# Inverting the chunk blocks of an RWKV-7 scan: masks moved to GpSimd, inverse and transpose written whole

## The chip, the cores and the metric

The kernel runs on one core of a Trainium2 chip. The metric is the device time of one execution in microseconds (us). Engines are named as in the profile: PE is TensorE, DVE is VectorE, ACT is ScalarE, POOL is GpSimd, SP is the sync engine.

## The reference

Two layers of a diffusion trunk over 512 latent and 256 context tokens, width 1024. A layer is a SwiGLU half step, a mixing step of four head groups side by side (latent attention, RWKV-7, neighbourhood attention, grouped-query attention), an output projection and a second SwiGLU half step. Only the RWKV-7 group bears on the change. For four heads of size 64 and for both directions it runs the recurrence

```python
def step(S, inp):
    r_t, w_t, k_t, v_t, kk_t, a_t = inp
    sa = jnp.einsum('bhij,bhj->bhi', S, kk_t)
    S = (S * w_t[:, :, None, :] - sa[..., None] * (kk_t * a_t)[:, :, None, :]
         + v_t[..., None] * k_t[:, :, None, :])
    return S, jnp.einsum('bhij,bhj->bhi', S, r_t)
```

over the context tokens first and, from that state, over the latent tokens. Everything is in float32.

## The kernel before

The kernel goes through the stages of a layer one after the other; each is a block in which every engine has its own instruction list, written out by hand and tied together by counting semaphores, and no stage begins before the last has ended. The recurrent stage is `rwkv` (from line 1656). It computes the recurrence in chunks of 64 tokens (`CH`). There are 12 chunks (`NCH`), two heads are worked on at a time, and so a round has 24 triangular matrices of 64x64: 12 units (`UNITS`) with two partition halves each (`hr(0)`, `hr(1)`). Four rounds (`ROUNDS`) are the two pairs of heads times the two directions.

A round on PE (from line 1929): two of four transposes to natural order (`turn`, line 1893), the first step of the inversion with the other two transposes between its groups, the low-rank products for the gates of the next round (`low_rank`, line 1879), the product of scores and values (line 1961), the inversion, the product of the inverse with `a_mv` (line 1986), the chunk products (lines 1997 to 2014) and the loop over the 12 chunk states (lines 2016 to 2044), into which the score tiles of the next round (`score_tile`, line 1902) are woven.

The inversion doubles the size of the inverted blocks in six levels (`LEVELS`), from blocks of 2 to one of 64. It keeps the inverse (`x_inv`) and its transpose (`xt_inv`), and works on the 12 units in three groups of four (`GROUPS`, `UG`). At a level from 1 to 5 PE multiplies the scores with the inverse so far, one group after the other, into the PSUM banks 6 and 7 in turn (line 1947). DVE multiplies each with the level's mask into `lx` (line 2118), which leaves the blocks of this level. Then PE forms both updates (lines 1976 and 1979), and DVE subtracts them from `x_inv` and `xt_inv` (lines 2128 and 2130). The last level makes the transpose alone. At level 0 the scores are turned with an identity (line 1947 as well) and DVE makes both first inverses by masks and by adding the identity (lines 2107 to 2112). A group's products wait for its `x_inv` and for the bank, a group's updates for its `lx`:

```python
for b in range(2):
    pe.matmul(ps[hr(b), g, o], xt_inv[hr(b), n, :], lx[hr(b), n, :], start=True, stop=True)
for b in range(2):
    mm = pe.matmul(ps[hr(b), 3 + g, o], lx[hr(b), n, :], xt_inv[hr(b), n, :], start=True, stop=True)
```

Both halves b read and write their own partitions, so a matmul uses the quarter (0, 0) or (1, 1) of the array. A float32 matmul of this kind leaves two records in the trace.

ACT in a round: the two tanh of the next round's gates and three affine operations on them (`gate_tanhs`, lines 1791 to 1802), the copy of the product of scores and values into `a_mv` (`copy_mv`, line 1782), for which PE waits ahead of the updates of level 1, then the exponentials of the next round (`decays`, lines 1817 to 1824), the copies `neg_w` of the product (line 1854), the chunk states (line 1863) and the copies of the transposes (line 1837). DVE, beside the inversion, sums the next round's decays by a scan in level 2 (`sum_decays`, line 1676), masks the score tiles (`mask_scores`, line 2093) and adds a round's outputs (lines 2157 to 2160) ahead of the next round's first step; PE waits for that sum ahead of the low-rank products. POOL makes the next round's features (`feature_products`, lines 1689 to 1711; in round 0 their last part, `first_ends`, lines 1748 to 1752).

## Time and profile before

| what | value |
|---|---|
| median of three runs | 3526.77 us (3523.99 to 3528.69) |
| profiled execution, first to last instruction (its span) | 3521.7 us |
| mean granted clock of TensorE | 0.987 |
| PE busy | 3358.1 us, 95% of the span |
| DVE busy | 1861.6 us, 53% |
| ACT busy | 1165.4 us, 33% |
| POOL busy | 422.0 us, 12% |

The profile gives the profiled execution's span and no other time of it; the times of the three runs hold what lies around the span as well. An engine's busy time counts its instructions and not its waits. Matmuls overlap each other and their ends are modelled, so a busy PE is not one at its peak. PEld is PE's weight load. In the timeline an entry joins instructions of one kind in a row, "x" is their number, and the bracket is the idle time of the engine before them and what ended it. The granted clock is a share of full speed.

### The profile page before, as it was taken

The page shows a single profiled execution, that of the slowest core. Times are in us where ns is not written, and L with a number is a line of the kernel's source. Part 1 is how long each engine was busy: PE and PEld are TensorE (multiplying, and loading weights), DVE is VectorE, ACT ScalarE, POOL GpSimd, SP SyncE. Part 2 cuts the span into 40 slices and gives each one's busy share as a digit, 9 for nine tenths or more (in the row PEclk, how much of TensorE's full clock was granted, in tenths as well). Part 3 has the DMA queues.
Part 4 walks back from the last instruction along what each step waited for, and adds up shares of the span by engine and source line. Part 5 has one row for each costly group of instructions (what it writes and reads, how often), then busy time and mean ns, then how long its engine had stood idle before and what let it go on. Part 6 is the DMA issues. An engine that isn't in the chain of part 4 may idle for free. (4 is left out here: it accounts for less than half of the span.)

```text
span 3521.7 us, 68997 instructions
## 1 busy us (share of the span) xinstructions
PE 3358.1 (95%) x28748; PEld 2883.8 (82%) x28748; DVE 1861.6 (53%) x2801; ACT 1165.4 (33%) x1778; POOL 422.0 (12%) x286
## 2 busy tenths in 40 slices
PE   7999999999978899999999999999999978899999
PEld 5888888885668878888888888888885668789897
DVE  4552554665765555544555552554644765555353
ACT  3321322226643233312223321222226632244231
POOL 2000002005222210000011000002004333020000
PEclk9999999999999999999999999999999999999999
DMA  5231222440000012222222221221430000022222
GB/s 207 89 103 64 89 92 70 137 155 31 2 18 3 3 55 89 95 84 82 91 82 68 96 95 67 95 93 55 146 113 31 2 18 3 15 84 92 93 90 95
DMA packets 68277, 263.47 MB, mean 75 GB/s; under 512 B 7552, under 2 KB 8704, under 8 KB 67456
## 3 DMA queue, kind: packets, MB, share of 16 engines
q1 hardware_dynamic: 67664, 256.95, 21.4%
q10 hardware_dynamic: 432, 3.88, 0.3%
q8 instruction: 142, 2.33, 0.3%
q14 instruction: 39, 0.32, 0.0%
HBM read 258.70 MB, written 2.10 MB: 74 GB/s over the span
## 5 line engine op out<-in xcount | busy, mean ns | idle before, releaser
L240 PE MATMUL ps<-hn_hi,w_hi 128*128 128x512 f32 (+1 forms) x3520 | 871.4, 328 | 16.3 <-DVE hn_lo L446 6.1
L240 PE MATMUL ps<-hn_hi,w_lo 128*128 128x512 f32 (+1 forms) x3520 | 871.9, 329 | 0.0
L240 PE MATMUL ps<-hn_lo,w_hi 128*128 128x512 f32 (+1 forms) x3520 | 867.6, 328 | 0.0
L217 ACT ACTIVATE w_hi<-raw 128x1024 fp32r<-128x1024 f32 (+1 forms) x300 | 338.6, 1129 | 1373.7 <-PE ps L240 1216.1
L222 DVE TENSOR_TENSOR w_lo<-raw,w_hi 128x1024 fp32r<-128x1024 f32 (+1 forms) x300 | 396.7, 1322 | 486.8 <-ACT w_hi L217 479.2
L240 PEld LDWEIGHTS ps<-hn_hi,w_hi 128*128 128x128 f32 x3520 | 546.6, 189 | 83.8 <-issue 17.6
L240 PEld LDWEIGHTS ps<-hn_lo,w_hi 128*128 128x128 f32 x3520 | 547.3, 190 | 61.3
L240 PEld LDWEIGHTS ps<-hn_hi,w_lo 128*128 128x128 f32 x3520 | 543.4, 189 | 61.0
L240 PE MATMUL ps<-g_hi,w_hi 128*128 128x512 f32 (+1 forms) x1424 | 398.5, 347 | 6.8 <-DVE g_lo L880 6.8
L240 PE MATMUL ps<-g_lo,w_hi 128*128 128x512 f32 (+1 forms) x1424 | 404.3, 351 | 0.0
L240 PE MATMUL ps<-g_hi,w_lo 128*128 128x512 f32 (+1 forms) x1424 | 398.8, 348 | 0.0
L240 PEld LDWEIGHTS ps<-g_hi,w_hi 128*128 128x128 f32 x1424 | 225.4, 188 | 44.5 <-DVE w_lo L222 7.2
L240 PEld LDWEIGHTS ps<-g_hi,w_lo 128*128 128x128 f32 x1424 | 228.9, 189 | 39.7
L240 PEld LDWEIGHTS ps<-g_lo,w_hi 128*128 128x128 f32 x1424 | 226.8, 189 | 34.7
L486 POOL TENSOR_TENSOR out_sb<-h 128x768 f32<-128x768 f32 x5 | 7.3, 1467 | 1663.5 <-DVE h L519 1663.5
L633 DVE TENSOR_TENSOR out_sb<-ps,rstd 128x770 f32<-128x770 f32 (+1 forms) x88 | 78.6, 894 | 239.8 <-PE ps L240 214.7
L643 DVE TENSOR_TENSOR out_sb<-ps,rstd 128x770 f32<-128x770 f32 (+1 forms) x88 | 78.6, 893 | 184.4 <-PE ps L240 184.4
L593 ACT ACTIVATE g_hi<-out_sb 128x768 f32 (+3 forms) x88 | 69.9, 794 | 211.0 <-DVE out_sb L649 211.0
L287 DVE SCALAR_TENSOR_TENSOR ps<-w_mod_one,cond_rows 128x1024 f32<-128x1024 f32 x109 | 133.6, 1226 | 10.8 <-DMA w_mod_one<-wmod 10.8
L287 DVE SCALAR_TENSOR_TENSOR w_mod_one<-w_mod_one,cond_rows 128x1024 f32<-128x1024 f32 x109 | 132.9, 1219 | 0.0
L654 DVE TENSOR_TENSOR g_lo<-out_sb,g_hi 128x768 f32 (+3 forms) x88 | 78.5, 892 | 93.4 <-ACT g_hi L593 93.4
L446 DVE SCALAR_TENSOR_TENSOR hn_lo<-h,moda,hn_hi (+1 forms) x88 | 92.6, 1094 | 51.4 <-ACT hn_hi L437 51.3
(276 smaller groups left out, 4238.0 us busy)
## 6 DMA issues: line engine op xcount, KB each, us to landing
raw<-wgu SPq DMA_DIRECT2D x176, 512.0 KB, 3.6
w_mod_one<-wmod SPq DMA_DIRECT2D x109, 512.0 KB, 3.5
raw<-wdn SPq DMA_DIRECT2D x64, 704.0 KB, 4.0
raw<-win SPq DMA_DIRECT2D x44, 512.0 KB, 5.0
w_mod_two<-wmod SPq DMA_DIRECT2D x19, 512.0 KB, 5.6
w_mod_first<-wmod_first SPq DMA_DIRECT2D x4, 2048.0 KB, 22.6
raw<-wout SPq DMA_DIRECT2D x16, 512.0 KB, 3.5
h<-xT ACTq DMA_DIRECT2D x1, 3072.0 KB, 9.8
```

What stands on the lines that cost most here:

```text
L217: act.activation(w_hi[s][:, 0:kt, :].rearrange("p k n -> p (k n)"), raw[s][:, 0:kt * P], ACT.Copy).then_inc(hi_ready[s].sem, 1)
L222: dve.tensor_tensor(w_lo[s][:, 0:kt, :].rearrange("p k n -> p (k n)"), raw[s][:, 0:kt * P], w_hi[s][:, 0:kt, :].rearrange("p k n -> p (k n ...
L240: mm = pe.matmul(out[:, o:o + b - a], w[:, k, :], m[:, k, a:b], start=(k == 0 and w is w_hi[s] and m is mov_hi), stop=(k == kt - 1 and w i ...
L287: mm = dve.scalar_tensor_tensor(out=products if w else ps[:, 4:7:2, :], in0=products, scalar=1.0, in1=cond_rows[:, w, :].rearrange("p (a b ...
L446: mm = dve.scalar_tensor_tensor(out=hn_lo[:, bass.ds(tile, 1), span].rearrange("p a t -> p (a t)"), in0=h[:, bass.ds(tile, 1), span].rearr ...
L486: pool.tensor_tensor(sum_sq[:, 0:NT], hv, hv, ALU.mult).then_inc(sq_summed.sem, 1)
L593: act.activation(g_hi[:, bass.ds(i, 1), 0:nt].rearrange("p a t -> p (a t)"), glu[:, 0:nt], ACT.Copy).then_inc(g_hi_ready.sem, 1)
L633: dve.tensor_tensor(slot_like(gate, nt), slot_all(0, nt), slot_like(rstd, nt), ALU.mult).then_inc(gate_scaled.sem, 1)
L643: dve.tensor_tensor(slot_like(glu, nt), slot_all(1, nt), slot_like(rstd, nt), ALU.mult).then_inc(up_scaled.sem, 1)
L654: dve.tensor_tensor(g_lo[:, bass.ds(i, 1), 0:nt].rearrange("p a t -> p (a t)"), glu[:, 0:nt], g_hi[:, bass.ds(i, 1), 0:nt].rearrange("p a ...
```

## The change

Only the recurrent stage is touched. GpSimd multiplies the raw scores with the mask of every level and group ahead of time (`step_blocks`) into six new tiles `step_lo`, in rounds 1 to 3 group by group after the features of that round. PE multiplies these instead of the raw scores, and writes the result to the opposite half. VectorE subtracts it from the identity, and PE then makes the new inverse and the new transpose whole and no longer an update; the inverse goes to one half and the transpose to the other. VectorE copies the inverse out of PSUM and ScalarE the transpose (`transposes_out`). The first step makes both from the masked scores, in banks 6 and 7 together, and VectorE adds the identity. In the two rounds of the backward direction the transpose of v is not made again. ScalarE's gate operations and exponentials are spread between the levels (`gate_decay`, `gate_rate` and `gate_key` are the three affine operations, `decays_to` the first two exponentials, `growth` the third and `decays_on` the last two), and the sum of a round's outputs moves behind the next round's first step. In the diff, cut and with less indentation:

```diff
+step_lo = [at(f"step_lo{i}", [P, UNITS, CH], R_W + k * TOK) for i, k in enumerate((8, 4, 5, 6, 7))]
...
+def step_blocks(pool, r, li, g):
+    d = ROUNDS[r][1]
+    mask = masks[:, d, 5:6, :] if li == 0 else masks[:, 1 - d, 5 + li:6 + li, :]
+    pool.wait_ge(wkv_masked.sem, wkv_masked.at(r * NTT + 2 * g + 2))
+    pool.tensor_tensor(step_lo[li][:, of_group(g), :], sc[:, of_group(g), 0, :], mask.broadcast_to([P, UG, CH]),
+                       ALU.mult).then_inc(lo_masked.sem, 1)
 def first_ends(pool, link):
     c3 = lambda x: x[:, :].rearrange("p (a b) -> p a b", b=CH)
...
     pool.wait_ge(features.sem, features.at(1))
     pool.tensor_tensor(c3(f[5]), total, c3(f[3]), ALU.subtract).then_inc(rest_ready.sem, 1)
     link(pool.tensor_copy(kd_sum[0][:, :], f[1][:, :]))
+    step_blocks(pool, 0, 0, 0)
     pool.wait_ge(exps_out.sem, exps_out.at(4))
     link(pool.tensor_tensor(bk_end[:, 1, :], bk_end[:, 0, :], f[1][:, :], ALU.mult))
+    for g in range(1, GROUPS):
+        step_blocks(pool, 0, 0, g)
     pool.tensor_tensor(bk_end[:, 0, :], bk_end[:, 0, :], f[2][:, :], ALU.mult).then_inc(features_end.sem, 1)
+    for li in range(1, LEVELS):
+        for g in range(GROUPS):
+            step_blocks(pool, 0, li, g)
+TURNED = [range(0 if d == 0 else 1, 4) for _, d in ROUNDS]
...
+def masked_until(r, li, g):
+    return r * MASK_OPS + (li * GROUPS + g if r == 0 else g * LEVELS + li) + 1
+first_step = [ps[:, 6 + k, 0:UG * CH].rearrange("p (a b) -> p a b", b=CH) for k in range(2)]
...
+    def transposes_out(r, li):
+        for g in range(GROUPS):
+            act.wait_ge(step_ready.sem, step_ready.at(r * STEPS + GROUPS * (li - 1) + g + 1))
+            act.activation(xt_inv[:, of_group(g), :],
+                           ps[:, 3 + g, 0:UG * CH].rearrange("p (a b) -> p a b", b=CH),
+                           ACT.Copy).then_inc(xt_ready.sem, 1)
     gate_tanhs(0)
...
+    decays_on(0)
     copy_natural(0)
     for r, (hp, d) in enumerate(ROUNDS):
+        more = r + 1 < len(ROUNDS)
+        if more:
             gate_tanhs(r + 1)
         copy_mv(r)
-        if r + 1 < len(ROUNDS):
-            decays(r + 1)
+        if more:
+            gate_decay(r + 1)
+        transposes_out(r, 1)
+        if more:
+            gate_rate(r + 1)
+        transposes_out(r, 2)
+        if more:
+            gate_key(r + 1)
+        transposes_out(r, 3)
+        transposes_out(r, 4)
+        if more:
+            decays_to(r + 1)
+        transposes_out(r, 5)
+        if more:
+            growth(r + 1)
         for g in range(GROUPS):
             act.wait_ge(w_ready.sem, w_ready.at(GROUPS * r + g + 1))
...
+        if more:
+            decays_on(r + 1)
         act.wait_ge(chunk_ready.sem, chunk_ready.at(2 * r + 1))
...
         hp, d = ROUNDS[r]
-        for i in range(2):
-            q = slice(64 * i + 32 * d, 64 * i + 32 * d + 32)
-            for a, e in spans:
+        for a, e in spans:
+            for i in range(2):
+                q = slice(64 * i + 32 * d, 64 * i + 32 * d + 32)
                 mm = pe.matmul(slots[i][:, a:e], lora[q, hp * P:(hp + 1) * P], u[q, U_WA, a:e],
                                start=True, stop=True)
-            mm.then_inc(lora_ready.sem, 1)
+                if e == NT:
+                    mm.then_inc(lora_ready.sem, 1)
...
-        for i in range(2):
+        for i in range(TURNED[r][0], 2):
             turn(r, i)
         pe.wait_ge(wkv_masked.sem, wkv_masked.at((r + 1) * NTT))
-        X0, M0, S0 = r * GROUPS * LEVELS, r * GROUPS * (LEVELS - 1), r * GROUPS * (LEVELS - 1)
-        for li in range(LEVELS):
+        for g in range(GROUPS):
+            pe.wait_ge(lo_masked.sem, lo_masked.at(masked_until(r, 0, g)))
+            if g >= 1:
+                pe.wait_ge(x_ready.sem, x_ready.at(r * STEPS + g))
+            x, xt = first_step
+            for i in range(UG):
+                n = g * UG + i
+                for b in range(2):
+                    pe.matmul(x[hr(b), i, :], step_lo[0][hr(b), n, :], K_["ident"][hr(b), hr(b)], start=True,
+                              stop=True)
+                for b in range(2):
+                    mm = pe.matmul(xt[hr(1 - b), i, :], K_["ident"][hr(b), hr(b)], step_lo[0][hr(b), n, :],
+                                   start=True, stop=True)
+            mm.then_inc(lx_ready.sem, 1)
+            if g < 2:
+                turn(r, g + 2)
+        if r >= 1:
+            pe.wait_ge(round_done.sem, round_done.at(r))
+        pe.wait_ge(nat_copied.sem, nat_copied.at(turns_until(r, 3)))
+        if r + 1 < len(ROUNDS):
+            low_rank(r + 1)
+        for n in range(UNITS):
+            for b in range(2):
+                mm = pe.matmul(slots[2][hr(b), n * CH:(n + 1) * CH], sc[hr(b), n, 2, :],
+                               v_rw[hr(b), n // 2, hr(n % 2)], start=True, stop=True)
+        mm.then_inc(mv_ready.sem, 1)
+        for li in range(1, LEVELS):
+            last = li == LEVELS - 1
             for g in range(GROUPS):
                 q = GROUPS * li + g
-                if li >= 1:
-                    pe.wait_ge(x_ready.sem, x_ready.at(X0 + q - GROUPS + 1))
-                if q >= 2:
-                    if q - 2 < GROUPS:
-                        pe.wait_ge(x_ready.sem, x_ready.at(X0 + q - 1))
-                    else:
-                        pe.wait_ge(lx_masked.sem, lx_masked.at(M0 + q - 1 - GROUPS))
+                pe.wait_ge(x_ready.sem, x_ready.at(r * STEPS + q - GROUPS + 1))
+                pe.wait_ge(lo_masked.sem, lo_masked.at(masked_until(r, li, g)))
+                if li == 1 and g == 0:
+                    pe.wait_ge(x_ready.sem, x_ready.at(r * STEPS + GROUPS))
+                if q - 2 >= GROUPS:
+                    pe.wait_ge(t_ready.sem, t_ready.at(r * STEPS + q - 2 - GROUPS + 1))
                 for i in range(UG):
                     n = g * UG + i
                     for b in range(2):
-                        mm = pe.matmul(ps[hr(b), 6 + q % 2, i * CH:(i + 1) * CH], sc[hr(b), n, 0, :],
-                                       K_["ident"][hr(b), hr(b)] if li == 0 else x_inv[hr(b), n, :],
-                                       start=True, stop=True)
+                        mm = pe.matmul(ps[hr(1 - b), 6 + q % 2, i * CH:(i + 1) * CH], step_lo[li][hr(b), n, :],
+                                       x_inv[hr(b), n, :], start=True, stop=True)
                 mm.then_inc(lx_ready.sem, 1)
-                if li == 0 and g >= 1:
-                    turn(r, g + 1)
...
             if li == 1:
                 if r + 1 < len(ROUNDS):
                     pe.wait_ge(gate_tanh.sem, gate_tanh.at(2 * (r + 1) + 2))
                 pe.wait_ge(mv_copied.sem, mv_copied.at(r + 1))
             for g in range(GROUPS):
-                pe.wait_ge(lx_masked.sem, lx_masked.at(M0 + GROUPS * (li - 1) + g + 1))
+                pe.wait_ge(t_ready.sem, t_ready.at(r * STEPS + GROUPS * (li - 1) + g + 1))
+                if li >= 2:
+                    pe.wait_ge(xt_ready.sem, xt_ready.at(r * STEPS + GROUPS * (li - 2) + g + 1))
                 for i in range(UG):
                     n = g * UG + i
                     o = slice(i * CH, (i + 1) * CH)
-                    if li < LEVELS - 1:
-                        for b in range(2):
-                            pe.matmul(ps[hr(b), g, o], xt_inv[hr(b), n, :], lx[hr(b), n, :], start=True,
-                                      stop=True)
-                    for b in range(2):
-                        mm = pe.matmul(ps[hr(b), 3 + g, o], lx[hr(b), n, :], xt_inv[hr(b), n, :],
+                    for b in (1, 0):
+                        mm = pe.matmul(ps[hr(b if last else 1 - b), 3 + g, o], lx[hr(1 - b), n, :],
+                                       xt_inv[hr(1 - b), n, :], start=True, stop=True)
+                    for b in (1, 0) if not last else ():
+                        mm = pe.matmul(ps[hr(b), g, o], xt_inv[hr(1 - b), n, :], lx[hr(1 - b), n, :],
                                        start=True, stop=True)
                 mm.then_inc(step_ready.sem, 1)
-        pe.wait_ge(x_ready.sem, x_ready.at(X0 + GROUPS * LEVELS))
+        pe.wait_ge(xt_ready.sem, xt_ready.at((r + 1) * STEPS))
...
+    def sum_outputs(r):
+        hp, d = ROUNDS[r]
+        dve.wait_ge(y_ready.sem, y_ready.at(r + 1))
+        dve.wait_ge(yloc_copied.sem, yloc_copied.at(r + 1))
...
         eye = K_["ident2"][:, 0:CH].rearrange("p (a b) -> p a b", a=1).broadcast_to([P, UG, CH])
-        def mask(i):
-            return masks[:, d, i:i + 1, :].broadcast_to([P, UG, CH])
         for g in range(GROUPS):
-            gs = slice(g * UG, (g + 1) * UG)
-            dve.tensor_tensor(xt_inv[:, gs, :], sc[:, gs, 0, :], mask(5), ALU.mult)
+            x, xt = first_step
             dve.wait_ge(lx_ready.sem, lx_ready.at(r * GROUPS * LEVELS + g + 1))
-            link(dve.tensor_tensor(x_inv[:, gs, :], ps[:, 6 + g % 2, 0:UG * CH].rearrange("p (a b) -> p a b", b=CH),
-                                   mask(4), ALU.mult))
-            dve.tensor_tensor(xt_inv[:, gs, :], xt_inv[:, gs, :], eye, ALU.add)
-            dve.tensor_tensor(x_inv[:, gs, :], x_inv[:, gs, :], eye, ALU.add).then_inc(x_ready.sem, 1)
+            dve.tensor_tensor(xt_inv[:, of_group(g), :], eye, xt, ALU.add)
+            dve.tensor_tensor(x_inv[:, of_group(g), :], eye, x, ALU.add).then_inc(x_ready.sem, 1)
+        if r >= 1:
+            sum_outputs(r - 1)
         for li in range(1, LEVELS):
             for g in range(GROUPS):
                 q = GROUPS * li + g
-                gs = slice(g * UG, (g + 1) * UG)
                 dve.wait_ge(lx_ready.sem, lx_ready.at(r * GROUPS * LEVELS + q + 1))
-                dve.tensor_tensor(lx[:, gs, :], ps[:, 6 + q % 2, 0:UG * CH].rearrange("p (a b) -> p a b", b=CH),
-                                  mask(5 + li), ALU.mult).then_inc(lx_masked.sem, 1)
+                dve.tensor_tensor(lx[:, of_group(g), :], eye,
+                                  ps[:, 6 + q % 2, 0:UG * CH].rearrange("p (a b) -> p a b", b=CH),
+                                  ALU.subtract).then_inc(t_ready.sem, 1)
             if li == 2 and r + 1 < len(ROUNDS):
                 sum_decays(dve, r + 1)
-            for g in range(GROUPS):
-                gs = slice(g * UG, (g + 1) * UG)
-                dve.wait_ge(step_ready.sem, step_ready.at(S0 + GROUPS * (li - 1) + g + 1))
-                dve.wait_ge(x_ready.sem, x_ready.at(r * GROUPS * LEVELS + GROUPS * (li - 1) + g + 1))
-                if li < LEVELS - 1:
-                    dve.tensor_tensor(x_inv[:, gs, :], x_inv[:, gs, :],
-                                      ps[:, g, 0:UG * CH].rearrange("p (a b) -> p a b", b=CH), ALU.subtract)
-                dve.tensor_tensor(xt_inv[:, gs, :], xt_inv[:, gs, :],
-                                  ps[:, 3 + g, 0:UG * CH].rearrange("p (a b) -> p a b", b=CH),
-                                  ALU.subtract).then_inc(x_ready.sem, 1)
+            for g in range(GROUPS if li < LEVELS - 1 else 0):
+                dve.wait_ge(step_ready.sem, step_ready.at(r * STEPS + GROUPS * (li - 1) + g + 1))
+                dve.tensor_copy(x_inv[:, of_group(g), :],
+                                ps[:, g, 0:UG * CH].rearrange("p (a b) -> p a b", b=CH)).then_inc(x_ready.sem, 1)
         dve.memset(state[:, 0, :], 0.0).then_inc(state_ready.sem, 1)
...
             mask_scores(r + 1)
-        dve.wait_ge(y_ready.sem, y_ready.at(r + 1))
...
+    pool.wait_ge(mix_loaded.sem, mix_loaded.at(16))
     first_ends(pool, link)
     for r in range(1, len(ROUNDS)):
         feature_products(pool, link, r)
+        for g in range(GROUPS):
+            for li in range(LEVELS):
+                step_blocks(pool, r, li, g)
```

## Rows read from the trace of the kernel before

**Rows 1.** The page's head.
```profile
span 3521.7 us, 68997 instructions
```

**Rows 2.** Stretches: start:end, length, busy PE PEld DVE ACT POOL, PEclk, DMA, GB/s.
```profile
998.20:1258.20 260.00, 218.23 (x5512) 192.74 (x5512) 146.57 (x296) 81.44 (x137) 71.27 (x41) 0.95 0.04 12
1027.35:1055.98 28.63, 24.41 (x729) 22.58 (x729) 17.83 (x46) 9.59 (x12) 14.23 (x9) 1.00 0.01 4
1083.20:1113.34 30.14, 25.95 (x729) 24.18 (x729) 17.75 (x46) 8.33 (x11) 14.17 (x9) 0.94 0.01 3
1198.70:1223.10 24.40, 22.50 (x720) 21.73 (x720) 16.31 (x46) 0.81 (x1) 0.00 (x0) 1.00 0.02 4
1087.40:1090.80 3.40, 1.32 (x38) 1.21 (x40) 0.74 (x2) 2.62 (x3) 0.00 (x0) 1.00 0.00 0
1090.80:1094.20 3.40, 3.40 (x71) 3.40 (x69) 1.50 (x4) 0.00 (x0) 0.00 (x0) 0.50 0.00 0
```

**Rows 3.** Timeline of PE, round 0: start, us, engine, line, operation, tiles, count.
```profile
1027.35 1.57 PE L1884 MATMUL ps<-u,lora 32*128 32x512 f32 x8 [0.90 <-ACT k_nat L1837]
...
1030.30 1.10 PE L1947 MATMUL ps<-x_inv,sc 64*64 64x64 f32 x32
...
1034.34 0.33 PE L1976 MATMUL ps<-lx,xt_inv 64*64 64x64 f32 x4 [2.11 <-issue]
...
1044.37 0.31 PE L1976 MATMUL ps<-lx,xt_inv 64*64 64x64 f32 x4
...
1049.12 0.31 PE L1976 MATMUL ps<-lx,xt_inv 64*64 64x64 f32 x4
...
1051.92 1.13 PE L1947 MATMUL ps<-x_inv,sc 64*64 64x64 f32 x32
1053.38 0.68 PE L1947 MATMUL ps<-x_inv,sc 64*64 64x64 f32 x16 [0.34 <-DVE lx L2118]
```

**Rows 4.** Timeline of DVE, round 0.
```profile
1039.69 1.75 DVE L1676 TENSOR_TENSOR_SCAN f<-scan_ones,f 128x768 f32<-128x768 f32 x1
...
1052.82 0.75 DVE L2118 TENSOR_TENSOR lx<-ps,masks 128x256 f32<-128x256 f32 x2
1054.10 0.42 DVE L2118 TENSOR_TENSOR lx<-ps,masks 128x256 f32<-128x256 f32 x1 [0.54 <-PE ps L1947]
```

**Rows 5.** Timeline of PE from 1020 us, two stretches; groups by line.
```profile
1020.02 0.34 PE L1913 MATMUL ps<-ar,bk 64*64 64x128 f32 x4 [0.34 <-DVE sc L2093]
...
1020.02 0.67 PE L1913 MATMUL ps<-ar,bk 64*64 64x128 f32 x16 [0.34 <-DVE sc L2093]
...
L1986 PE MATMUL ps<-a_mv,xt_inv 64*64 64x128 f32 x48 | 2.8, 271 | 0.5 <-DVE xt_inv L2130 0.5
```

**Rows 6.** Groups by line and shape, POOL and ACT.
```profile
L1513 POOL TENSOR_TENSOR u<-u,shift_prev 128x255 f32<-128x255 f32 x16 | 11.6, 724 | 0.0
...
L1513 POOL TENSOR_TENSOR u<-u,shift_next 128x255 f32<-128x255 f32 x16 | 10.2, 636 | 0.0
...
L1469 ACT ACTIVATE probs_t<-ps 128x256 f32<-128x256 f32 x32 | 12.1, 378 | 10.6 <-PE ps L1403 10.6
```

**Rows 7.** Timeline of ACT, round 0, ahead of the steps of level 1.
```profile
1032.52 1.03 ACT L1802 ACTIVATE f<-f,ka_mid,half_ka 128x768 f32<-128x768 f32 x1
1033.45 0.79 ACT L1782 ACTIVATE a_mv<-ps 128x768 f32<-128x768 f32 x1
```

**Rows 8.** Timeline of DVE between rounds 0 and 1, and 1 and 2.
```profile
1071.64 0.69 DVE L2093 TENSOR_TENSOR sc<-ps,masks 128x512 f32<-128x512 f32 x1 [0.75 <-PE ps L1913]
...
1077.29 0.69 DVE L2093 TENSOR_TENSOR sc<-ps,masks 128x512 f32<-128x512 f32 x1 [0.63 <-PE ps L1913]
...
1136.24 0.96 DVE L2160 TENSOR_TENSOR y_sum<-y_sum,y_loc 128x768 f32<-128x768 f32 x1
```

**Rows 9.** Timeline of POOL, features of round 1.
```profile
1057.29 1.81 POOL L1708 TENSOR_TENSOR bk<-bk,f 128x768 f32<-128x768 f32 x1
```

**Rows 10.** Instructions on the tile masks: ns min/median/max.
```profile
L2107 DVE TENSOR_TENSOR xt_inv<-sc,masks x24: 417/417/1065, 1022.1 to 3020.2; 128x256 f32<-128x256 f32 x24
```

More of the change, by code:

```diff
@@ L1783, in copy_mv @@
                                        ACT.Copy).then_inc(mv_copied.sem, 1)
+                    half = small[:, HALF_COL:HALF_COL + 1]
                     def gate_tanhs(r):
@@ L1808, in key_norm, with spans_of, decays_to @@
                         act.activation(y_sum[hp][:, :], y_sum[hp][:, :], ACT.Exp, scale=-0.5).then_inc(rsq_ready.sem, 1)
-                    def decays(r):
-                        hp, d = ROUNDS[r]
-                        before, through, rest = (f[4], f[3], f[5]) if d == 0 else (f[5], f[6], f[4])
+                    def spans_of(r):
+                        return (f[4], f[3], f[5]) if ROUNDS[r][1] == 0 else (f[5], f[6], f[4])
+                    def decays_to(r):
+                        before, through, _ = spans_of(r)
                         if r >= 1:
-                            act.wait_ge(nat_turned.sem, nat_turned.at(4 * r))
+                            act.wait_ge(nat_turned.sem, nat_turned.at(turns_before[r]))
                         act.wait_ge(exps_in.sem, exps_in.at(r + 1))
@@ L1827, in copy_natural @@
                     def copy_natural(r):
-                        for i in range(4):
-                            act.wait_ge(nat_turned.sem, nat_turned.at(4 * r + i + 1))
+                        for i in TURNED[r]:
+                            act.wait_ge(nat_turned.sem, nat_turned.at(turns_until(r, i)))
                             src = turn_slot(i)
@@ L2096, in mask_scores @@
                                                   [P, 2, 4 * CH]), ALU.mult).then_inc(wkv_masked.sem, 1)
+                    def sum_outputs(r):
+                        hp, d = ROUNDS[r]
+                        dve.wait_ge(y_ready.sem, y_ready.at(r + 1))
+                        dve.wait_ge(yloc_copied.sem, yloc_copied.at(r + 1))
+                        if d == 0:
+                            dve.tensor_tensor(y_sum[hp][:, :], slots[0], y_loc[:, :], ALU.add).then_inc(round_done.sem, 1)
+                        else:
+                            link(dve.tensor_tensor(y_loc[:, :], slots[0], y_loc[:, :], ALU.add))
+                            dve.tensor_tensor(y_sum[hp][:, :], y_sum[hp][:, :], y_loc[:, :],
+                                              ALU.add).then_inc(round_done.sem, 1)
+                        dve.wait_ge(round_done.sem, round_done.at(r + 1))
@@ L2153, in _ @@
                             mask_scores(r + 1)
[L2154 to L2162 removed]
+                    sum_outputs(len(ROUNDS) - 1)
                     def gained(hp):
```

69 lines of the change are left out of this document (28 added, 41 removed).

## The prediction, made before the changed kernel was run

> **What bounds the kernel now.** I took the span first, then the engines' busy time by stage, then the timeline of one round, engine by engine. The span is 3521.7 us [rows 1]; the median of the runs is 3526.8, so 5.1 us lie around the span, and I carry them unchanged. The recurrent stage takes 260.0 us in the first layer [rows 2] and runs once more, by the same code, in the second; I count each gain twice. The change touches nothing else. Nothing of another stage runs beside it, so what is saved in it comes off the end. TensorE is busy for 218 of the 260 us. Each stage has four rounds, and in each the block inversion takes the largest part: from the first low-rank product to the first product with the finished inverse 28.6 us in round 0 and 30.1 in round 1 (round 2 is like it), and 24.4 in round 3, which has no gates to prepare [rows 2].
>
> In that stretch the levels are a loop between TensorE and VectorE. Level 4: its 96 step records run from 1049.12 to 1051.92, 29.2 ns a record, then the score products of level 5 [rows 3]. The third group's score products wait for a PSUM bank that VectorE frees ("0.34 <-DVE lx"), start at 1053.38 and last 0.47. VectorE's first mask starts at 1052.82, later than the products allow, since it is still subtracting [rows 4]. From row to row: a score group's start to the operation that reads it, 0.72 us (1053.38 to 1054.10); such an operation's start to the product that waits for it, 0.56 (1052.82 to 1053.38). These rebuild a level of before: 0.72 + 0.56 + 0.47 for the scores, 2.80 for the steps, 0.18 for the late first mask, in all 4.73; the trace has 4.75 from the steps of level 3 to those of level 4 (1044.37 to 1049.12).
>
> **The change, part by part.**
>
> Step products. Before, a unit's four matmuls (x and its transpose, two halves) use two quarters of the array in turn. Now the inverse is written to the opposite half, so that the four lie in four quarters. Nearest are the score tiles, which go over four quarters in the same order: 16 records of 128 columns in 0.67 us, of which the last record's own time is 0.27, so the starts are spread over 0.40, four records per 110 ns or so. The product with a_mv, on two quarters, needs 2.8 us for 48 such records (0.27 each), two per 109. And after a wait four score records start within 0.04 us of the stretch shown [rows 5]. So four quarters do run at once. At 64 columns two of them cost 58 ns a pair (twice 29.2); I take 58 for four: 0.47 us for a group instead of 0.94. The other end is 0.94, no gain. The Trainium skill (TensorEngine Tiling (Array Packing), Instruction Overhead) gives each matmul some 60 cycles of overhead; taken as issue, an estimate from it is 25 ns a record, 0.80 a group, and a time near 3500. The score tiles' 27 ns a record over all does not exclude it, their four starts in 0.04 us speak against it.
>
> A level. VectorE has three subtractions from the identity (same shape and sources as the masks, 0.42) and three copies; the transposes' copies go to ScalarE (0.38) [rows 4, 6]. Scores: 0.72 + 0.56 + 0.47 = 1.75. Steps 3 x 0.47 = 1.41. The first copy starts at 1.75 + 0.47 + 0.25 = 2.47 and frees TensorE at 3.03, before it is done at 3.16. So a level is 3.16 against 4.75, bound by TensorE. ScalarE's copies (3 x 0.38, from 2.47) are wanted 1.75 into the next level, so one gate operation of 0.9 to 1.0 [rows 7] fits between two levels at no cost; were the cover gone it would cost up to its own length.
>
> Level 2 holds the decay scan, 1.75 on VectorE [rows 4]. It starts at 2.34, ends at 4.09, and only then come the copies: 4.61 for the level. The shorter level uncovers what was nearly hidden. It falls in rounds 0 to 2.
>
> Last level. Its steps, on two quarters as before, end at 3.16; ScalarE's last copy starts 0.21 later, takes 0.38, and 0.15 later the product starts: 3.90, where the trace has 4.06 (1051.92 to 1055.98) [rows 2, 3]. Exponentials between the last two levels (two, 1.6 us) just fit.
>
> Level 1. Before, its steps wait for a_mv, which ScalarE copies only after five gate operations: scores at 1030.30, steps at 1034.34 [rows 3, 7]. Now the copy follows the two tanh directly and ends 4.0 us after the low-rank product, before the scores are through (2.95 + 1.75). The wait, 2.3 us, goes. In rounds 1 and 2 the idle time had a second price: TensorE was busy for 1.3 of 3.4 us and then ran at a granted clock of 0.50 [rows 2], which explains 30.1 against 28.6. The 1.5 goes too.
>
> Inversion in sum, from the low-rank product: 2.95 + 3 x 3.16 + 4.61 + 3.90 = 20.9. Gains: round 0 7.7, rounds 1 and 2 9.2 each, round 3 (1.40 + 4 x 3.16 + 3.90 = 17.9) 6.5. Together 32.6 a layer, 65.2 in all.
>
> Start of a round. The first step's sums need both PSUM banks, so its groups go one by one: 0.47, then 0.25, two additions (0.75), 0.15, some 1.6 us a group. In round 1 the last score tile is masked at 1077.98 [rows 8]; one turn (0.75) is dropped in rounds 1 and 3 because v stands already. The last addition ends near 1082.8, then comes the sum of outputs (0.95), now behind the additions, and the low-rank product waits for it: 1083.9 against 1083.2 [rows 2], 0.7 lost, in round 3 the same. In round 2 there are two such sums and all four turns [rows 8]: 1.45 lost. In round 0 GpSimd masks three groups ahead of its end features, and the third turn waits for these: 0.95 lost. In sum 3.8 a layer, 7.6 in all.
>
> Clock. TensorE now stands 2 to 3 us before the low-rank products of rounds 1 to 3. Idle time of 2.1 us was followed by 0.50 in two rounds of three before. Between none and 1.5 us in each of six places, I take half, 4.5.
>
> GpSimd. 18 masks a round of 128x256. The nearest rows are 255 columns: 0.64 and 0.72 [rows 6]; I take 0.68. In rounds 1 to 3 the third group's first mask is the 13th operation, and the first can start when the second tile is masked, 1072.34 [rows 8]: 1072.4 + 8.8 = 1081.2, just ahead of the 1081.35 at which TensorE wants it. Cost nothing, at 0.72 half a us. Its features for round 1 are ready at 1059.1 now [rows 9], more than ten us before the second score tile is masked at 1071.64 [rows 8]; the shorter inversion leaves about six. The loop's other orders (low-rank spans, decays in pieces) lie beside other work and cost nothing; no DMA is added or moved.
>
> Sum: 65.2 - 7.6 - 4.5 = 53 us. 3526.8 - 53 = 3474 (span 3469).
>
> **The rivals.** *A, the quarters do not run together at 64 columns.* For: no row has 64-column records faster than 29 ns. Against: [rows 5]. A level is 4.57; 1.41 more in 13 levels a layer, 37 in all: 3510. Halfway, 3492.
>
> *B, slower than before: GpSimd's masks hold the first step.* Place: the third group's first mask, 13 operations after the second score tile. Each 0.1 us more per mask costs 1.3 in six rounds, 7.8. It eats the 53 when a mask takes 1.37, twice the row; at 1.5 the time is 1092 - 1081.35 = 10.5 later six times: 3537. For it: a VectorE operation that met a GpSimd one took 1.07 instead of 0.42 [rows 10]. The Trainium skill (GPSIMD Engine Reference, Specifications) says that GpSimd contends with VectorE operations that have two SBUF inputs; the pair in [rows 10] is such a case, and the rule is what would make B. Against it: the new VectorE operations beside the masks all read PSUM, apart from one sum.
>
> *C, the clock.* If TensorE, sparser in the first steps, falls to half clock once more in each round and gets nothing back: 8 x 1.7 more, 3488.
>
> *D, ScalarE paces the levels* (the change does not do what it says): three copies and a gate operation are 2.1 of 3.16; it needs copies of 0.75. Then 3500; I give it next to nothing.
>
> **How the numbers follow.** Forecast 0.66, A with its halfway 0.16, C 0.11, B 0.05, D 0.02. The forecast's own width is the start (nothing to 12 us), the clock (nothing to 9) and up to 3 for masks: 3462 to 3484. The range of 8 in 10 takes in C and the larger part of A's way (3492 to 3510): 3461 to 3505. About 0.2% (7 us) is what a measurement here can tell from no change. Faster by more 0.93, within it 0.02, slower 0.05.
>
> **What would show it.** Step products of level 4 in about 1.4 us (A: 2.8); levels 3.2 us apart, level 2 4.6; GpSimd's masks at 0.6 to 0.75; TensorE's wait ahead of the low-rank product of round 1 released by the sum of outputs, at 2 us; steps of level 1 within 1.9 us of its scores; granted clock 1.00 in the levels of rounds 1 and 2. Wrong would be a step group over 0.6, a mask over 0.9, or a level that ends on ScalarE.

## The result, and the profile after

The changed kernel takes 3504.47 us (median of 4 runs, 3501.39 to 3511.65) beside 3525.38 for the kernel before in the same comparison: a ratio of 0.9943, 95% interval 0.9929 to 0.9957, about 21 us faster. The forecast was a gain of 53. The profiled execution is the slowest of the four runs (3511.65), so its span stands only 11.9 under that of [rows 1]; 5.4 us are lost ahead of the first recurrent stage, where the change touches nothing. The first recurrent stage itself went from 260.0 us [rows 2] to 250.4. The page's head after:

```profile
span 3509.8 us, 69813 instructions
PE 3327.1 (95%) x29108; PEld 2846.1 (81%) x29108; DVE 1808.4 (52%) x2633; ACT 1207.1 (34%) x1894; POOL 522.4 (15%) x430
```

Stretches of the first recurrent stage, for [rows 2] (start:end, length, busy PE, PEld, DVE, ACT, POOL, PEclk, DMA share, GB/s): the stage; the inversions of rounds 0 and 1 from the low-rank product to the product with `a_mv`, and of round 3 from the product of scores and values; then four stretches of round 1.

```profile
1003.60:1254.00 250.40, 201.36 (x5692) 173.10 (x5692) 119.73 (x212) 102.38 (x195) 121.27 (x113) 0.93 0.04 13
1033.41:1057.12 23.71, 18.96 (x730) 17.03 (x730) 13.62 (x31) 13.53 (x25) 19.46 (x19) 1.00 0.02 4
1084.98:1114.12 29.14, 23.48 (x728) 21.22 (x729) 12.84 (x29) 12.35 (x24) 12.15 (x9) 0.82 0.02 4
1196.80:1219.05 22.25, 17.59 (x720) 16.23 (x720) 13.27 (x30) 6.58 (x16) 0.89 (x2) 1.00 0.02 5
1084.00:1086.10 2.10, 1.12 (x6) 0.65 (x8) 0.93 (x2) 0.00 (x0) 1.91 (x3) 1.00 0.04 8
1086.10:1089.60 3.50, 3.50 (x66) 2.90 (x64) 0.00 (x0) 1.69 (x2) 0.00 (x0) 0.51 0.00 0
1099.80:1103.20 3.40, 3.28 (x108) 3.09 (x107) 1.54 (x4) 0.77 (x2) 3.40 (x3) 0.50 0.02 5
1110.00:1113.40 3.40, 3.37 (x63) 3.40 (x64) 0.85 (x3) 1.62 (x4) 3.13 (x2) 0.50 0.02 5
```

Round 0 took 23.7 us where the prediction had 20.9, round 1 29.1 (before 30.1), round 3 22.3 where it had 17.9. So the inversions miss. Levels 1 to 4 of round 0 one after the other, each from its first score product to that of the next level, in the same columns:

```profile
1036.13:1039.31 3.18, 3.03 (x158) 2.92 (x156) 1.92 (x5) 2.71 (x5) 3.18 (x6) 1.00 0.02 5
1039.31:1043.76 4.45, 3.29 (x153) 3.04 (x148) 3.92 (x8) 3.10 (x7) 1.39 (x3) 1.00 0.02 4
1043.76:1046.97 3.21, 3.06 (x144) 2.95 (x145) 2.46 (x7) 0.88 (x3) 3.13 (x3) 1.00 0.02 5
1046.97:1053.24 6.27, 3.59 (x156) 3.17 (x149) 2.81 (x7) 1.38 (x4) 6.19 (x4) 1.00 0.01 3
```

The first and the third are the predicted level (3.18 and 3.21 for 3.16), the second is nearly the predicted level with the scan (4.45 for 4.61). The fourth should be 3.16 again and takes 6.27, more than the 4.75 of before. What does TensorE wait for? The waits of PE in the levels of round 3 (engine, line, what ended the wait: us in total, times, longest), first of the kernel before, then of the changed one:

```profile
PE ps L1947 <- DVE lx L2118: 1.3, 4, 0.3
```
```profile
PE ps L2057 <- issue: 2.8, 3, 1.7
PE ps L2060 <- issue: 0.6, 1, 0.6
PE ps L2042 <- DVE lx L2205: 0.2, 1, 0.2
```

"issue" is a wait for nothing that the profile shows: no engine, no semaphore. PE's timeline in rounds 0 and 3 shows where (start, us, engine, line, operation, tiles, count, idle time before):

```profile
1048.70 1.32 PE L2042 MATMUL ps<-x_inv,step_lo 64*64 64x64 f32 x27 [1.05 <-issue]
...
1053.12 0.33 PE L2060 MATMUL ps<-lx,xt_inv 64*64 64x64 f32 x3 [1.61 <-issue]
...
1206.21 0.27 PE L2057 MATMUL ps<-xt_inv,lx 64*64 64x64 f32 x2 [1.75 <-issue]
```

They stand in the middle of a group of matmuls, with no wait for a semaphore at that place. Two stretches in the columns of the first table, each from the end of one such stop to the start of the next:

```profile
1048.70:1053.10 4.40, 2.79 (x126) 2.45 (x125) 2.12 (x5) 0.77 (x2) 4.32 (x3) 1.00 0.02 4
1206.21:1209.90 3.69, 2.97 (x125) 2.73 (x126) 2.11 (x5) 0.77 (x2) 0.00 (x0) 1.00 0.02 4
```

In each 251 matmul and weight load records; with TensorE's 5 semaphore instructions that the trace has between the same two stops that makes 256 instructions. Counted over the whole trace, there are 25 such stops in the levels of the eight rounds, 0.5 to 2.1 us from the last start before to the first start after, 28.5 us in all. From one of them to the next the trace has 256 instructions or a multiple of it (512, 2048, 2304), without exception. (Two of the 25 the profile puts down to a wait for `lx` or `xt_inv` that fell on the same place.) Not every 256th instruction brings a stop: levels 1 to 3 of round 0 pass three of them. And in the DMA queues of the inversion of round 0 there is one that carries instructions (packets, MB, share of 16 engines); it brought six packets of 16 KB in 23.7 us:

```profile
q8 instruction: 6, 0.10, 1.7%
```

One of them begins at 1046.32 and takes 0.91, just ahead of the stop that ends at 1048.70. It is so at every stop. Those of the first round 3 (us from the span's start; "landed" is the packet's start and its duration together):

| packet of the instruction queue begins | landed | TensorE goes on | next packet begins |
|---|---|---|---|
| 1203.58 | 1204.65 | 1206.21 | 1207.54 |
| 1207.54 | 1208.59 | 1209.93 | 1211.35 |
| 1211.35 | 1212.45 | 1213.73 | 1214.94 |
| 1214.94 | 1216.10 | 1217.43 | 1218.68 |

In all 25 TensorE goes on 1.2 to 1.6 us after such a packet has landed, and between two stops the queue brings exactly one packet for each 256 instructions. That was the theory I went to test, called F in the expectations: **TensorE runs out of instructions.** A level is 144 records and their 144 weight loads, 288 instructions; before, they were spread over 4.75 us, now they would go in 3.16. Beside it stood the clock: in the profiled execution the first stage, behind its first score tiles, held 17 us at half clock, that of before 6.8.

### The profile page after: what moved, and what is told of

Its sections match the earlier page's. It is cut to its first block and busy times, and to the rows that moved or that the text cites. A ratio compares the mean times of both kernels' runs of the same rounds, so it can differ in the third digit from the quotient of the medians.

```text
span 3509.8 us, 69813 instructions
## 1 busy us (share of the span) xinstructions
PE 3327.1 (95%) x29108; PEld 2846.1 (81%) x29108; DVE 1808.4 (52%) x2633; ACT 1207.1 (34%) x1894; POOL 522.4 (15%) x430
```

## The experiments

**1. Half the instructions.** In the levels only one partition half is worked on; the other half's results are left out. The edit, shortened:

```diff
-for b in range(2):          # scores of a level
+for b in range(1):
-for b in (1, 0):            # both updates
+for b in (0,):
```

> Levels 1 to 5 of the changed kernel with only one of the two halves b (scores and updates alike); the other half's results are left out, every other instruction on every engine stays. A quarter of the array has as many columns to stream as before, but TensorE has half the instructions in a level (144 weight loads and matmuls instead of 288). Theory F (feed: TensorE stops at each 256th instruction for the next block of its program, which needs 3.5 to 4.9 us from one boundary to the next): no stops in the levels, levels 1, 3 and 4 at 3.2 us, level 2 at 4.6, from the first scores to the product with a_mv 18 us in all of rounds 0 to 2, against 21.0, 25.2 and 20.2 in the changed kernel. Theory W (ScalarE's transposes or GpSimd's masks come late): these engines do the same, so the stops and the 20 to 25 us stay.

One run took 3507.88 us. A level without a stop, then a stretch of levels at the other clock:

```profile
1035.02:1037.80 2.78, 2.64 (x81) 2.53 (x79) 1.71 (x5) 2.52 (x5) 2.78 (x6) 1.00 0.00 0
1042.50:1059.50 17.00, 16.53 (x221) 16.34 (x221) 6.71 (x17) 6.25 (x13) 15.39 (x10) 0.50 0.01 2
```

PE's waits in round 0's levels:

```profile
PE ps L2042 <- DVE x_inv L2212: 1.3, 1, 1.3
PE ps L2042 <- DVE lx L2205: 0.2, 1, 0.2
```

No wait on "issue" is left, as F says. But the time did not fall: with half the work TensorE dropped to half clock for 14 to 20 us in six of eight rounds (161 us at half clock in the two stages, 64 in the changed kernel). From the first scores to the product with `a_mv` rounds 0 to 2 took 20 to 22 us, where 18 were expected. As a test of the total these rounds are spoiled by the clock, and they show how dear the clock can be: the levels grew to about 4.4 us. The last round of each layer stayed at full clock and is the clean test. From its first scores to the product with `a_mv`, with half the instructions and then in the changed kernel:

```profile
1201.29:1216.26 14.97, 13.55 (x350) 12.88 (x346) 11.87 (x30) 6.58 (x16) 0.00 (x0) 1.00 0.02 4
```
```profile
1197.98:1219.06 21.08, 16.41 (x687) 15.06 (x683) 13.27 (x30) 6.58 (x16) 0.00 (x0) 1.00 0.02 5
```

VectorE and ScalarE do the same operations in both (x30, x16), and TensorE has no wait on "issue" in the first. Theory W, which puts the stops down to ScalarE or GpSimd, falls. The same stretch of the second layer has 14.96 and 20.97. With all instructions the prediction has 16.5 for it (4 x 3.16 + 3.90).

**2. Two quarters instead of four.** The inverse and the transpose stay in the half they come from, in the first step too; all else of the change stands. The edit, shortened:

```diff
-pe.matmul(ps[hr(1 - b), 6 + q % 2, ...], step_lo[li][hr(b), n, :], ...)
+pe.matmul(ps[hr(b), 6 + q % 2, ...], step_lo[li][hr(b), n, :], ...)
-pe.matmul(ps[hr(1 - b), g, o], xt_inv[hr(1 - b), n, :], lx[hr(1 - b), n, :], ...)
+pe.matmul(ps[hr(b), g, o], xt_inv[hr(b), n, :], lx[hr(b), n, :], ...)
...
-pe.matmul(xt[hr(1 - b), i, :], K_["ident"][hr(b), hr(b)], step_lo[0][hr(b), n, :], ...)   # first step
+pe.matmul(xt[hr(b), i, :], K_["ident"][hr(b), hr(b)], step_lo[0][hr(b), n, :], ...)
```

> The changed kernel with inverse, transpose and scores kept in their own half, so that the matmuls use two quarters of the array as before; number and order of instructions stay. My prediction's sum would make a level 4.57 instead of 3.16 us and the time about 37 us longer than that of the changed kernel, 3541. Theory F: at 29.2 ns a record, 256 instructions last 3.7 us, about what the feed allows, so that the levels are 4.6 to 4.8 and hardly stop: 22 to 23 us from the first scores to a_mv, 1 to 3 us a round more than the changed kernel, 3508 to 3525.

3524.38 us (3520.82 to 3528.31), ratio to before 0.9998, interval 0.9988 to 1.0007. So the four quarters are worth 20 us, where the prediction's sum has 37 (1.41 in each of 26 levels). The 37 leave something out: the 24 groups of the first steps run on four quarters too. Their 32 records start within 0.48 us in the changed kernel and within 0.93 here, 11 us in all. So without the feed 48 were to be expected, and 28 of them are missing. PE's waits in the levels of round 1:

```profile
PE ps L2057 <- issue: 0.8, 1, 0.8
PE ps L2042 <- DVE lx L2205: 0.4, 2, 0.3
```

With 29 ns a record there is one stop of 1.0 and one of 0.5 us in the four rounds of the first stage, against 13 us of them with four quarters. The quarters do what the prediction took them to do; the feed takes more than half of it back.

**3. The stream by itself.** Behind the output of the changed kernel, TensorE runs three rows of 320 matmuls each that wait for nothing (640 records a row): four quarters with 64 columns, two quarters with 64, four quarters with 128. The edit, with `four` and `two` for the lists of quarters:

```diff
+for quarters, cols in ((four, 64), (two, 64), (four, 128)):
+    for n in range(320 // len(quarters)):
+        for i, o in quarters:
+            pe.matmul(ps[hr(o), (i + 2 * o) % 4, 0:cols], K_["ident"][hr(i), hr(i)],
+                      h[hr(i), 0, 0:cols], start=True, stop=True)
```

> The changed kernel, and behind its output TensorE alone runs three rows of 320 float32 matmuls without a wait: 64 columns over four quarters, 64 columns over two, 128 columns over four; 1280 weight loads and matmuls each. If the array sets the pace: 14.6, 29.2 and 27.3 ns a record, so 9.3, 18.7 and 17.5 us. Theory F: the first takes as long as five blocks of 256 instructions need, at 3.5 us or more each, 17.5 to 22 us, with stops every 256 instructions, and the other two are at the edge of it. The time of the whole kernel is 50 to 70 us longer for the added work.

One run took 3554.91 us. PE's timeline of the three rows, whole:

```profile
3496.82 3.49 PE L2306 MATMUL ps<-h,const 64*64 64x64 f32 x222 [1.12 <-PEq L535]
3504.21 2.97 PE L2306 MATMUL ps<-h,const 64*64 64x64 f32 x128 [3.90 <-issue]
3508.23 5.85 PE L2306 MATMUL ps<-h,const 64*64 64x64 f32 x256 [1.05 <-issue]
3515.45 3.48 PE L2306 MATMUL ps<-h,const 64*64 64x64 f32 x128 [1.38 <-issue]
3519.20 33.61 PE L2306 MATMUL ps<-h,const 64*64 64x64 f32 x1186 [0.26 <-issue]
```

And stretches (the last two of TensorE alone have fewer columns: busy PE, PEclk, DMA share, GB/s): the first row before its first stop, that stop, the second row, the third; then two blocks of the first row, each from one start behind a 256th instruction to the next:

```profile
3496.90:3499.90 3.00, 3.00 (x209) 3.00 (x213) 0.00 (x0) 0.00 (x0) 0.00 (x0) 1.00 0.62 231
3500.30:3503.90 3.60, 0.01 (x2) 0.00 (x0) 0.00 (x0) 0.00 (x0) 0.00 (x0) 1.00 0.93 341
...
3520.00:3530.00 10.00, 10.00 (x350) 10.00 (x348) 0.00 (x0) 0.00 (x0) 0.00 (x0) 1.00 0.02 5
3540.00:3550.00 10.00, 10.00 (x376) 10.00 (x372) 0.00 (x0) 0.00 (x0) 0.00 (x0) 1.00 0.02 5
```
```profile
3508.23:3511.98 3.75, 3.69 (x128) 0.50 0.02 4
3511.98:3515.45 3.47, 2.10 (x128) 1.00 0.02 5
```

The first 222 records go at under 15 ns each; after that TensorE stops, and goes on in pieces of 128 or 256 records, which is one or two times 256 instructions, with stops between them. The first row takes 19.1 us (3496.8 to 3515.9), where the array's pace would give 9.3 and F had 17.5 to 22. The piece of 256 records is two blocks; its first ran at half clock, 27 ns a record, and at its end there is next to no stop. Its second, at full clock again, is done after 2.1 us and waits until 3.47. From 3519.20 on, in the second and third row, at 29 and 27 ns a record, there is no stop in 1186 records: 256 instructions then take 3.5 to 3.7 us.

So a block lasts 3.5 to 4.0 us, whether its records go at 14.6 or at 27 ns: the starts behind the 256th instructions are 3504.21, 3508.23, 3511.98, 3515.45 and 3519.20. What the time is made of shows in the instruction queue. Behind each of the first four the next packet begins 1.1 us later and takes 0.9 to 1.4, and the next block starts 1.4 to 1.6 after it has landed. In this stream that is a chain of three delays for one block, while the DMA engines are idle (share 0.02). Ahead of that TensorE lives on a store: no packet of this queue begins between 3457.58 and 3502.02, and yet the first 446 instructions of the row start at full pace. How large the store is was not tested; it would explain why the levels of round 0 run ahead of the feed for three blocks.

The longest stop, 3.9 us, fell while the output was stored and the DMA engines were 93% busy. Its packet took 0.96 us, like the others, but began only 1.9 us after TensorE had stopped, where those of the kernel's stops began before. Whether the busy queues delayed it I did not try apart. In the kernel the stops also come where DMA is idle (share 0.02).

The Trainium skill (Runtime: NRT & Kernel Launch, Instruction fetch mechanics) says that instructions come in blocks of 256 and that a crossing is mostly hidden. The block is what the stops show; hidden the crossing is not, at 14.6 ns a record.

**4. One level fewer**, in both kernels. The last doubling of the blocks is left out; the difference is the price of a full level in its place.

```diff
-GROUPS, LEVELS = 3, 6
+GROUPS, LEVELS = 3, 5
```

> The changed kernel with one full level fewer in the inversion (LEVELS 5 in place of 6, everything else of the program as it is; the last doubling of the blocks is left out, so the inverse is of blocks of 32 only). The difference to the changed kernel is the price of a level in its place, eight times. By the prediction's sum (a level 3.16 us): 25 us, 3479 beside 3504. Theory F (288 instructions of a level come in no faster than TensorE's instruction feed gives them, 256 in 3.5 to 4.9 us once its store is used up, with the half clock on top): 4.0 to 4.6 a level, 32 to 37 us, 3467 to 3472. Rival H (the stops come at the 256th instructions wherever they fall, so that they only move to other work when a level is taken out): 25 us, as the sum.

> The kernel before with one full level fewer in the inversion (LEVELS 5 in place of 6; the last doubling of the blocks is left out). A level of before is 4.75 us with 29 ns a record and no stops: 8 x 4.75 = 38, 3486 to 3489 beside 3525. Theory F and the prediction say the same of this one. It is the measure beside which the changed kernel's level is read: if both lose the same 38, the changed level costs nothing less than the old one and the gain came from the wait for a_mv alone.

The changed kernel went to 3469.85 us (3462.13 to 3472.20), ratio to before 0.9842, interval 0.9826 to 0.9859: 34.6 us less, 4.3 a level. The kernel before went to 3489.66 (3488.69 to 3493.29), ratio 0.9898, interval 0.9882 to 0.9915: 36.5 less, 4.6 a level, just outside the 3486 to 3489 expected for 4.75. With the intervals on both sides a changed level costs 3.5 to 5.4 us: the prediction's 3.16 lies outside, and whether it is cheaper than the old one at all can't be told from these two. The excess is not the same for every level. With one fewer, rounds 1 and 2 took

```profile
1077.40:1098.10 20.70, 17.18 (x586) 15.31 (x586) 10.31 (x23) 9.75 (x19) 7.65 (x5) 0.92 0.02 3
1127.70:1148.00 20.30, 16.80 (x584) 15.28 (x584) 10.32 (x23) 9.71 (x19) 8.91 (x6) 0.92 0.01 3
```

from low-rank product to `a_mv`, 3.0 and 2.6 over the prediction's 17.7, where the full ones were 8.2 and 4.1 over its 20.9. Rival H, stops that only move elsewhere, would have left 25 and falls.

**5. The wait for `a_mv` alone.** The kernel before, with ScalarE's copy ahead of the three affine gate operations.

```diff
+def gate_tanhs(r, part=0):      # part 0: the two tanh; part 1: the affine ones
...
 copy_mv(r)
 if r + 1 < len(ROUNDS):
+    gate_tanhs(r + 1, 1)
     decays(r + 1)
```

> The kernel before with one part of the change alone: ScalarE copies the product of scores and values (a_mv) right behind the two tanh, and the three affine gate operations come after it. By the prediction's own step for level 1 the wait of TensorE ahead of the updates of level 1 goes in rounds 0 to 2 (2.3 us each) and with it the half clock of rounds 1 and 2 (1.5 us each): 6.9 + 3.0 = 9.9 a layer, 20 us in all, 3504 to 3510 beside 3524, and granted clock 1.00 in the levels of rounds 1 and 2. Theory F (the stops at each 256th instruction and the half clock ate the gain of the change, and this term was right): the same, since two quarters with 29 ns a record never outrun the feed; no gap of over 1 us in TensorE's levels. Rival G (the half clock is not caused by this wait but comes in any round start with idle time): only the waits go, 14 us at most, and the half clock stands elsewhere in the round; 3510 to 3518. Rival N (the wait is only shifted, since the gate operations then delay the exponentials and decays): nothing, 3520 to 3526.

3509.88 us (3509.43 to 3512.19), ratio 0.9955, interval 0.9939 to 0.9972: 16 us, four fifths of what the whole change gives, from moving one copy ahead of three operations. The inversions of rounds 1 and 2, which took 30.1 before:

```profile
1082.90:1109.30 26.40, 24.24 (x730) 22.60 (x730) 17.82 (x46) 8.35 (x11) 14.22 (x9) 1.00 0.02 4
1137.20:1163.70 26.50, 24.35 (x730) 22.68 (x730) 17.81 (x46) 8.35 (x11) 14.26 (x9) 1.00 0.01 3
```

Clock 1.00 in both, and no half clock is left in the rounds behind the first score tiles of either stage. So the two rivals fall, G (the half clock comes anyway) by the clock and N (the wait only shifts, no gain) by the time. The step for level 1 was right: 2.3 + 1.5 = 3.8 predicted for such a round, 3.7 measured.

**6. The start of a round.** First, in the changed kernel, the sum of a round's outputs between the first step's additions instead of behind them; then, on top of it, the product of scores and values ahead of the wait for that sum, and ScalarE's copy of it ahead of the two tanh.

```diff
 dve.tensor_tensor(x_inv[:, of_group(g), :], eye, x, ALU.add).then_inc(x_ready.sem, 1)
+if r >= 1:
+    sum_outputs(r - 1, g)       # g 0: to y_loc, g 1: to y_sum
```
```diff
-if r >= 1:
-    pe.wait_ge(round_done.sem, round_done.at(r))
...
 mm.then_inc(mv_ready.sem, 1)    # product of scores and values
+if r >= 1:
+    pe.wait_ge(round_done.sem, round_done.at(r))
```

> The changed kernel with the sum of a round's outputs on VectorE between the additions of the first step (behind those of group 0, a second sum behind those of group 1), where VectorE waits anyway. By my sum the low-rank product starts 0.9 us earlier in rounds 1 and 3 and 1.8 in round 2: 7 us in all, and some stretches at half clock go with the idle time: 3491 to 3498. If the idle time is taken by something else (the end of the transposes' copies), it stays at 3502 to 3505.

> The version with the sum of outputs between the first step's additions, and in it the product of scores and values put ahead of the wait for that sum and of the low-rank products (ScalarE then copies it ahead of the two tanh). TensorE's 1.4 us of this product then fill time in which it stood (2 to 3 us ahead of the low-rank products of rounds 1 to 3), so 1.0 to 1.4 us in each of six rounds, 6 to 8 us, and up to as much again if the half clock goes from the starts of the rounds. Theory F with its clock part: 3487 to 3493 beside 3500. Rival P (TensorE was idle there but the stops at the 256th instructions only move with it, and the copy ahead of the tanh delays the gates): 3497 to 3502, no change. Rival Q (a half-clock stretch falls on other work instead): 3495 and the half clock as long as before in sum.

The first took 3499.62 us (3497.23 to 3503.87), ratio 0.9930, interval 0.9912 to 0.9949, 4.9 us less than the changed kernel by the medians (the intervals overlap). The second took 3494.17 (3493.08 to 3497.70), ratio 0.9908, interval 0.9891 to 0.9924: the fastest of all and 10 us under the changed kernel. PE's waits around the low-rank product of round 1, in the changed kernel and in the second version:

```profile
PE ps L1952 <- DVE y_sum L2184: 1.7, 1, 1.7
PE ps L2010 <- POOL step_lo L1754: 0.2, 1, 0.2
```
```profile
PE ps L2010 <- POOL step_lo L1754: 0.2, 1, 0.2
PE ps L2010 <- DVE x_inv L2203: 0.2, 1, 0.2
```

The wait for `y_sum` is gone. In the profiled executions the half clock behind the first score tiles of both stages is 34 us in the changed kernel, 24 with the sum early, 10 with the product ahead. These are one execution each, and that of the changed kernel had the lowest clock of its four (0.982, the others 0.984 to 0.987; 0.983 to 0.986 with the sum early, 0.986 to 0.987 with the product ahead), so how much of the 24 us is due to the edits is open. The stops on "issue" are still there (1.6 and 1.5 us in round 1's levels). Both lie 1 to 2 us beyond the near end of what was expected: the first was to be 3491 to 3498, the second 3487 to 3493. Rival P (3497 to 3502, no change from the second edit) is unlikely but not ruled out: the second time lies 5.5 us under the first by the medians, and the two intervals overlap. Rival Q (half clock as long as before) doesn't fit the one profile. That both edits together gain over the changed kernel is clear of the noise, barely (0.9891 to 0.9924 beside 0.9929 to 0.9957).

## Why the prediction was off

Its numbers against the runs:

- *Four quarters at once*: right. 96 step records take 1.40 us, 14.6 ns each. Rival A falls. (Its price of 37 was too low by the first steps' 11 us: with two quarters the sum gives 3521 and not 3510, and experiment 2 measured 3524.) The Trainium skill (TensorEngine Tiling (Array Packing), Instruction Overhead) has some 60 cycles for a matmul, from which the prediction, taking them as issue, estimated 25 ns a record. As a limit on issue the trace doesn't bear it out; whether a quarter has such an overhead, with 58 ns from one of its records to the next, no run here tells.
- *A level, 3.16 "bound by TensorE"*: **the step that failed.** It counted what TensorE needs for matmuls that it has. It did not ask whether 288 instructions can reach it in 3.16 us. The 3.16 holds where no 256th instruction comes late (3.18 and 3.21 in levels 1 and 3 of round 0); by experiment 4 a full level costs 4.3. That is 1.1 more in 26 levels (13 a layer: the last of each round and those with the scan have sums of their own), 30 of the 32 us that are short: with 4.3 the sum gives 23, and 21 were measured. The 4.3 is the price of the one level that was left out, known to within 3.5 and 5.4; that it holds for the other levels is taken, not shown. But two other counts come to the same: the stops are 28.5 us, and experiment 2 misses 28.
- *Level 2 with the scan*: 4.45 for 4.61, right. *Level 1 without its wait*: right, by experiment 5.
- *Start of a round*: right in kind and size. The low-rank product of round 1 waits for the sum of outputs; from the last score tile's end to that product it took 0.7 us more than before (0.7 forecast), in round 2 1.7 (1.45), and experiment 6 gives 5 of the 7.6 us back by the medians. Outside the inversions the two stages took 7.4 us more than before in the profiled executions, where the sum has 7.6.
- *Clock, 4.5*: right in sign, too small in the profiled execution, which is the slowest of the four. There 34 us of the rounds ran at half clock against 13.6 before. Up to half of the difference of 20, 10 us, is the loss. The sign "1.00 in the levels of rounds 1 and 2" failed: the first layer has 0.82 and 0.86. The inversions took 100 us a layer where the sum has 80.6 (3 x 20.9 + 17.9), an excess of 39 in all: 28.5 of it stops and about 10 the clock. That split is by reading; no run takes one away and leaves the other. With the 5.4 us lost ahead of the first stage, and without the 4.5 that the sum had for the clock, that makes 40 of the 41 by which this execution's span missed the 3469 forecast. The half clock at 1086.10 follows 2.1 us with PE busy for 1.12, after its wait for the sum of outputs; the later ones follow a level with a stop in it. Rival C (13.6 us by the clock) came true in part, beside the stops.
- *GpSimd*: its masks take 0.73 each, 144 of them, and TensorE's matmuls waited 0.2 us for them in four places (0.9 in all) where they were to cost nothing. Rival B falls:

```profile
L1754 POOL TENSOR_TENSOR step_lo<-sc,masks 128x256 f32<-128x256 f32 x144 | 99.5, 734 | 44.1 <-DVE sc L2174 43.7
```

- *ScalarE*: three copies in 1.32 (3 x 0.44, with the step from one to the next, where 0.38 was taken), not pacing. Rival D falls.

The rows of before had a hint. There the instruction queue brought six packets in 28.6 us as well, and nobody waited: 4.8 us for each. A change that wants as many in two thirds of the time had to ask what the shortest distance between them could be. No row of before would have given the number, but a bound could have stood in the sum: the level at 3.16 is 288 instructions, and the fastest long run of TensorE in the trace before, 29 ns a record, is 3.7 us for 256. Read as a bound, that gives 4.2 a level, and 3501 for the kernel.

## What to carry to other kernels

When matmuls get shorter, count instructions and not only columns. Here, TensorE on 64x64 tiles over four quarters eats 256 instructions in 1.9 us and is fed them in 3.5 to 4.0; over a level of 288 that leaves the old time nearly as it was. And before rebuilding a loop, take the one wait in it that has nothing to do with the loop: a copy moved ahead of three operations gave four fifths of this change. Work that needs nothing belongs ahead of a wait, not behind it: the last 10 us came from one sum and one product moved up.

## What was not expected of the hardware

- Stops of TensorE that no semaphore explains, at every 256th instruction, once it takes 256 of them in much less than 3.5 us: 0.5 to 2.1 us each in the kernel, up to 3.9 in the bare stream. There, with records of 27 ns or more, one of 0.3 at the start of the second row and none in the 1186 records behind it.
- The stops end 1.2 to 1.6 us after a 16 KB packet of the instruction queue has landed, 25 times out of 25. In the stream the packet for the next block begins only 1.1 us into a block. Between two stops, in the kernel as in the stream, 256 instructions never took less than 3.5 us.
- Half the matmuls in the same levels made no faster kernel: 3507.88 for 3504.47, with 161 us of the two stages at half clock against 64. Where the clock stayed at full speed, in the last rounds, the levels did get shorter, 15.0 us for 21.1.
